# Down phase of a two-block layer kernel: loads and norm of the next x moved to steps 16 to 22

### Which function is being tuned?

```python
def rms_norm(x, gain):
    y = x * lax.rsqrt(jnp.mean(x * x, axis=-1, keepdims=True) + RMS_EPS)
    return y * gain

def reference(x, ...):
    h = rms_norm(x, norm_mix)
    q, k, v, u, g = split(h @ w_in)
    branch_a = window_attention(q, k, v, sinks, bias) @ w_attn_branch
    branch_b = s5_mixer(u, ...) @ w_ssm_branch
    x = x + (sigmoid(g_A) * branch_a + sigmoid(g_B) * branch_b) @ w_out
    h = rms_norm(x, norm_ffn)
    x = x + (gelu(gate) * val) @ w_down      # val, gate: causal conv of h @ w_up; D_FF = 2816
    return rms_norm(x, norm_final)
```

### What was edited?

The four loads of the next x go with steps 16, 18, 20 and 22 instead of 7, 8, 9 and 10, behind the loads of the residual (steps 11 to 14, unchanged). The squares of its two halves go to steps 17 and 21 (before: 7 and 9), the variance, root and scaling to 18 and 22 (before: 8 and 10). The arithmetic and the number of instructions stay.

```diff
+X_LOADS = (16, 18, 20, 22)
+X_NORMS = (18, 22)
...
                     load_step(blk, t)
-                    if blk + 1 < BLOCKS and 7 <= t < 11:
-                        load_x(sp, blk + 1, t - 7, t - 6)
+                    if blk + 1 < BLOCKS and t in X_LOADS:
+                        j = X_LOADS.index(t)
+                        load_x(sp, blk + 1, j, j + 1)
                     if 11 <= t < 15:
                         j = t - 11
                         sp.dma_start(xres[:, 2 * j:2 * j + 2, :], x2[:, 2 * j:2 * j + 2, :]).then_inc(x2_in[j], 16)
...
                     value_hi(t)
-                    if blk + 1 < BLOCKS and t in (7, 9):
-                        h = (t - 7) // 2
+                    if blk + 1 < BLOCKS and t + 1 in X_NORMS:
+                        h = X_NORMS.index(t + 1)
                         x_squares(blk + 1, 4 * h, 4 * h + 4)
-                    if blk + 1 < BLOCKS and t in (8, 10):
-                        x_root(blk + 1, (t - 8) // 2)
+                    if blk + 1 < BLOCKS and t in X_NORMS:
+                        x_root(blk + 1, X_NORMS.index(t))
...
-                    if blk + 1 < BLOCKS and t in (8, 10):
-                        h = (t - 8) // 2
+                    if blk + 1 < BLOCKS and t in X_NORMS:
+                        h = X_NORMS.index(t)
                         norm_var(stat_x, 4 * h, 4 * h + 4, sq_x, (blk + 1) * TT + 4 * h + 4, var_x)
...
                     step_lows(t)
...
-                    if blk + 1 < BLOCKS and t in (8, 10):
-                        x_scaled(blk + 1, (t - 8) // 2)
+                    if blk + 1 < BLOCKS and t in X_NORMS:
+                        x_scaled(blk + 1, X_NORMS.index(t))
```

### Where does the old version spend its time?

The page is one execution under the profiler, slowest core; times in us unless marked ns, Lnnn a source line. Parts: engine busy times, 40 slices in busy tenths (PEclk is TensorE's granted clock), DMA queues, the critical chain, the costliest instruction groups (busy, mean ns, idle before and its releaser), DMA issues.

```text
span 2440.3 us, 33112 instructions
## 1 busy us (share of the span) xinstructions
PE 2394.8 (98%) x11450; PEld 1962.8 (80%) x11450; DVE 1726.8 (71%) x2569; ACT 747.5 (31%) x1431; POOL 846.3 (35%) x689
## 2 busy tenths in 40 slices
PE   7999999999999999999999999999999999999997
PEld 6887778887888888878888777888878888888886
DVE  6965555637999999989750345465478888888896
ACT  4145114213333333332222441142233333333222
POOL 2422223531555555523233222236113333333221
PEclk9999999999999999999999999999999999999999
DMA  6276553441343444598522545435212222217963
GB/s 209 67 189 151 173 167 123 152 167 61 129 139 128 133 142 149 210 372 285 178 98 79 127 118 187 149 123 196 99 58 89 86 77 77 95 66 267 347 222 138
DMA packets 178278, 367.33 MB, mean 151 GB/s; under 512 B 22344, under 2 KB 60008, under 8 KB 178168
## 3 DMA queue, kind: packets, MB, share of 16 engines
q1 hardware_dynamic: 135568, 278.23, 34.7%
q10 hardware_dynamic: 42600, 87.64, 10.5%
HBM read 277.20 MB, written 88.60 MB: 150 GB/s over the span
## 4 chain that ended last, share of the span: by engine, by line
PE 92%; DVE 3%; DMA 2%; ACT 1%; issue 1%; SPq 0%; POOL 0%; DVEq 0%; ACTq 0%; POOLq 0%
PE ps L497 29%; PE ps L499 29%; PE ps L498 29%; PE ps L2239 1%; PE ps L2241 1%; PE ps L2221 1%; PE ps L2042 1%; PE ps L2178 1%; PE ps L2189 1%; PE ps L2169 1%; DMA ff<-z 1%; PE ps L2092 0%; DVE act_lo L1853 0%; DMA step_w<-tw 0%; DMA gates<-junk 0%
## 5 line engine op out<-in xcount | busy, mean ns | idle before, releaser
L844 POOL CAST slot_hi<-pair_raw 128x512 fp32r<-128x512 f32 x220 | 197.3, 904 | 399.3 <-PE ps L499 310.6
L497 PE MATMUL ps<-act_hi,w_hi 128*128 128x512 f32 x832 | 330.7, 398 | 0.0
L499 PE MATMUL ps<-act_hi,w_lo 128*128 128x512 f32 x832 | 324.5, 390 | 0.0
L498 PE MATMUL ps<-act_lo,w_hi 128*128 128x512 f32 x832 | 323.9, 389 | 0.0
L798 POOL CAST w_hi<-w_raw 128x1024 fp32r<-128x1024 f32 x72 | 77.2, 1073 | 647.4 <-PE ps L499 622.7
L497 PE MATMUL ps<-act_hi,slot_hi 128*128 128x512 f32 x704 | 274.3, 390 | 1.8 <-DVE pre L1806 1.5
L499 PE MATMUL ps<-act_hi,slot_lo 128*128 128x512 f32 x704 | 273.9, 389 | 0.0
L498 PE MATMUL ps<-act_lo,slot_hi 128*128 128x512 f32 x704 | 273.9, 389 | 0.0
L497 PE MATMUL ps<-act_hi 128*128 128x512 f32 x616 | 241.8, 392 | 5.7 <-DVE act_lo L1857 5.7
L499 PE MATMUL ps<-act_hi,act_lo 128*128 128x512 f32 x616 | 240.7, 391 | 0.0
L498 PE MATMUL ps<-act_lo,act_hi 128*128 128x512 f32 x616 | 240.7, 391 | 0.0
(11 more groups left out here) (320 smaller groups left out, 4876.3 us busy)
## 6 DMA issues: line engine op xcount, KB each, us to landing
w_raw<-in_wu SPq DMA_DIRECT2D x88, 512.0 KB, 3.6
pair_raw<-in_wu SPq DMA_DIRECT2D x88, 512.0 KB, 3.9
step_f<-ff SPq DMA_DIRECT2D x88, 512.0 KB, 5.2
ff<-z SPq DMA_DIRECT2D x44, 512.0 KB, 2.6
gates<-junk ACTq DMA_DIRECT2D x64, 256.0 KB, 2.1
sig<-gates ACTq DMA_DIRECT2D x32, 512.0 KB, 5.4
tbl_o<-tables ACTq DMA_DIRECT2D x32, 384.0 KB, 3.6
step_w<-in_wu SPq DMA_DIRECT2D x22, 512.0 KB, 6.5
```

What stands on the lines that cost most here:

```text
L497: nc.tensor.matmul(out, lh, rh, start=first, stop=False, skip_group_check=onto)
L498: nc.tensor.matmul(out, lh, rl, start=False, stop=False, skip_group_check=onto)
L499: return nc.tensor.matmul(out, ll, rh, start=False, stop=last, skip_group_check=onto)
L844: nc.gpsimd.tensor_copy(slot_hi[j][:, :, :], src).then_inc(slot_half[KIND[j]], 1)
```

### What were the times without the change?

| | |
|---|---|
| median of 3 runs | 2441.06 us (2440.95 to 2443.32) |
| profiled execution | 2442.07 us, span 2440.3 us, granted clock 0.997 |
| PE busy | 2394.8 us, 98% |
| DVE busy | 1726.8 us, 71% |
| POOL busy | 846.3 us, 35% |
| ACT busy | 747.5 us, 31% |
| DMA over the span | 367.33 MB, mean 151 GB/s |

### What was predicted before the run?

TensorE was taken to bound the down phase; the whole gap and its slow clock should go, 2441.06 - 8.4 = 2432.7 us, and with a brief wait at step 22, 2433 us, range 2431 to 2438.

### What happened to the run time?

New time over old: 0.9969, so close to no change.

| | before | after |
|---|---|---|
| median, 8 runs each | 2441.01 us (2440.19 to 2443.32) | 2433.61 us (2432.90 to 2434.41) |
| span of the profiled execution | 2440.3 us | 2432.2 us |
| granted clock, mean | 0.997 | 0.998 |
| PE busy | 2394.8 us | 2392.5 us |

The ratio is 0.9969, 95% interval 0.9960 to 0.9977: faster by 0.31%, 7.4 us by the medians and 8.1 us by the two spans.

What follows compares the result with a forecast made beforehand.

Steps and rivals of the forecast that it cites:

- 38 products missing in one window of 20 us: First block, stretch from 1060 us: 52 products against 90 in the second block; 8.4 us, of which 5.68 us idle gap.
- a wait at step 22: TensorE, first block: brief wait from the norm's scalings and 4 MB more loads; about 1 us allowed, less in the likeliest case.
- The control in the same trace: Second block's same stretch, no loads of next x, DMA engines as busy: 90 products, so residual loads alone cost nothing there.
- Two gates: VectorE before step 9's gap ends: 6.33 us idle before the variance of next x, then 0.99 us for step 11's operands.
- the way to a slower kernel that it named, a late x: Step 22: late x makes the variance block VectorE, TensorE stalls as at step 9, half clock again; 2447 us, slower 0.05.

### Why was the prediction right?

Forecast were 2433 us, 2431 to 2438; measured were 2433.61. The main cause is shown: 4 MB of loads of the next x in SyncE's queue, three of the four loads ahead of the store of the last ff tile, the fourth ahead of the loads of step 11. With loads of an eighth of the size, and the norm still in its old place at steps 7 to 10, the kernel took 2433.14 us, ratio 0.9969 to the kernel before, the same as the change's; it leaves out seven eighths of the next x, so it prices the bytes and is no replacement. With the loads in their old place and only the norm late, TensorE's gap ahead of step 9 stayed at 5.25 us and the kernel took 2446.05 us.

- **The size of the gain.** The forecast counted 38 products missing in one window of 20 us as 8.4 us, idle gap and half-clock products together, and gave back about 0.3 us for a wait at step 22. The window now holds all 90. The wait at step 22 came out larger: 4 products missing in its window, 0.9 us by the same count, of which 0.48 us is idle time. That leaves 7.5 us; the medians differ by 7.4 and the spans of the two profiled executions by 8.1. The interval of the ratio is 0.0017 wide, about 4 us, so agreement to half a us is more than the runs can show.
- **The control in the same trace.** The second block runs the same steps and residual loads without any x, and had no gap; it foretold how the first block runs without x. It held.
- **Two gates, both closed by the same loads.** The forecast named the variance (6.33 us of VectorE's idle time) and the operands of step 11 (0.99 us more). These idle times stand one behind the other and don't measure the gates. With the variance out of the way VectorE sat 12.81 us for step 11's operands alone, and TensorE gained only 0.4 us. With the last x load behind step 11's, the variance came at 1067.98 us, VectorE then had nothing more to wait for, and the gap rose from 5.68 to 7.51 us. So each of the two held VectorE by itself in one of these kernels, and taking away the early loads opens both. The forecast did not say by which way the loads delayed step 11. SyncE issues nothing while it waits for the store of the last ff tile, and this store landed 13.6 us after its issue before and 7.9 us after the change; but no run took that wait away, so how much of the delay is due to the wait and not to the bytes alone is not shown.
- **What happens at step 22.** The forecast allowed up to 1 us for a brief wait, because VectorE got 6.0 us more work where it was busy 57.45 of 60 us and the DMA engines got 4 MB more. The first reason came true and the second cost nothing, and the way to a slower kernel that it named, a late x, was not taken: the variances of steps 18 and 22 waited for no load. The 2447 us given for that way do not follow from its words either: a stall as long as the old one, with its slow products, would give 2432.7 + 8.4 = 2441.1 us. The wait is VectorE's own work, which this timeline of the changed kernel shows, scaling and then the eight additions that TensorE needs for step 22:

```profile
1128.05 2.74 DVE L1462 TENSOR_SCALAR xin<-xin,rstd_x 128x1024 f32<-128x1024 f32 x4
...
1135.04 4.86 DVE L1876 TENSOR_TENSOR xres<-xres,ps 128x512 f32<-128x512 f32 x8
```

- **A danger that the forecast left out.** TensorE was ready for step 22 at 1135.4 us, as the first addition ran. That is how thin the margin is: where early loads left VectorE behind after the first gap, the same norm at step 22 made TensorE wait 2.6 us with four loads early and 3.8 us with three, at half clock after, and the kernels took 2446.05 and 2444.25 us. With the second half of the norm at step 26 they took 2440.72 and 2438.53 us. So moving the norm alone made the kernel slower, by 0.22% (0.13% to 0.32%); the move of the loads is the gain, and it also gives VectorE the lead that pays for the late norm.
- **Half clock.** In the kernel before, products behind the gap of 5.68 us were 0.43 us apart, with a granted clock of 0.50 from 1071 to 1076 us, against 0.23 us apart before it; they were part of the 8.4 us, and they went with the gap. The Trainium skill, "TensorE: Matmul & The Clock Gate", section "Back-to-back issue gap", gives about N/1.2 ns at the lower level; the estimate from it for 512 columns is 427 ns, and the trace agrees.

Two kernels that weren't run leave questions open. One is how much the changed kernel would win with the norm's second half at step 26 and late loads; its wait at step 22 is 0.48 us. The other leaves the loads early and the norm late and puts VectorE's sum of step 11 behind the low parts of step 10, which TensorE waits for. The high parts of step 10 were done at 1060.4 us in the kernel with only the norm late, 4.6 us before VectorE began that sum; by an estimate from that trace the low parts could have been ready near 1063.4 us, before TensorE ran out of work at 1064.5 us. So the loads are a cause of the gap that is shown, and VectorE's order may be a second one that the same gap needs.

### What carries over to other kernels?

A prefetch that nothing needs for a long time still costs if it stands in a full queue ahead of loads that are needed soon, or of a store that the issuing engine waits for: count the bytes ahead and divide by the rate of the stretch (here 10.7 us counted, 11.75 us measured). Where an engine waits for one input, look whether work that others wait for, and whose own input has landed, stands behind it in its program. Idle times that follow one another before an engine don't rank their causes; the landing time of each input against the time at which it was needed does. Work moved off a crowded stretch needs a place where the receiving engine has a lead, and should go behind, not ahead of, the operations that release the bottleneck.

### What did the runs show of the hardware?

- Delay by queued bytes was close to linear. Against the changed kernel, with no load of x ahead of the store, SyncE's next issue behind the store came 8.16 us later with 3.15 MB ahead (386 GB/s) and 0.97 us later with 0.39 MB, where the loads of x had an eighth of their size (405 GB/s). Leaving out one 1 MB load ahead of step 11's operands moved their landing from 1065.1 to 1061.9 us, 3.2 us, of which 0.5 us was already there at SyncE's issue behind the store; the other 2.7 us make 394 GB/s.
- Short gaps cost more than their idle time. After 0.48 us TensorE's products, but for the first, started 0.23 us apart; after 2.52 us, with three loads early, seven of the products behind it were 0.43 us apart, and 20 products are missing in the window, so that 2.5 us of idle time cost 4.4 us.
- How many products ran at half clock behind a gap did not follow its length. In the profiled executions 12 were 0.43 us apart after 5.25 us of idle time, 7 after 5.18 us in the kernel that differs only in the norm's second half at step 26, and 8 after 7.51 us.

The window with the gap of 2.52 us, in the run with three loads early, and then those with 5.25 and 5.18 us; the mean granted clock stands third from the end:

```profile
1060.00:1080.00 20.00, 17.48 (x70) 13.95 (x70) 14.90 (x22) 3.45 (x6) 5.42 (x7) 0.91 1.04 400
...
1060.00:1080.00 20.00, 14.75 (x53) 11.64 (x52) 11.98 (x17) 2.68 (x5) 4.60 (x5) 0.83 1.03 392
1060.00:1080.00 20.00, 14.82 (x59) 11.82 (x58) 12.12 (x18) 2.54 (x5) 4.46 (x5) 0.91 1.03 393
```
